# The third layer's MLP in two phases, with seven products for eight in its up half as well

## What was changed

The MLP `mlp2` is cut in two phases (`pe_two_phase`).

*Up phase.* The 4096 inner columns are 16 pairs of 128-column tiles. Pairs 0 and 1 are done as before (eight plain up tiles). Pairs 2 to 15 are each a 2 by 2 product (two halves of the 1024 inputs, two tiles, two token halves) done with seven products of 4 x 3 = 12 matmuls (`pe_up_product`). The sums of halves of `U` are made once (`dve_row_sums`, split by `act_row_sum`, `dve_row_sum`); the sums of weights for every pair on DVE (`dve_weight_sums`, four of 128x512). The products accumulate in PSUM: "6" adds to "1", "5" to "6", "3" to "5", "4" to "7", "2" starts alone; ACT copies "1", "6" and "7" out in between (`act_up_copy`), and DVE adds a copy to a bank (`dve_result`: result 11 from "1" and "2", 22 from "7" and "5", 21 from "6" and "4"; 12 is read from the bank of "3"). ACT takes relu and square. DVE makes four sums of the four results (`dve_result_sums`: S1, S3, S2, S4), and POOL stores seven 128x512 operands of every pair to DRAM. SP loads a pair's 1 MB of weights when the operands of the pair two earlier are split. `H` is stored to DRAM ahead of it, since its place is used for sums of `U`.

*Down phase.* Fourteen products (two halves of eight pairs, seven each, order "1", "7", "6", "5", "4", "3", "2" twice), each of four steps of 24 matmuls: 4 token tiles x 4 x 2 x 3 = 96 matmuls (`pe_down_product`). SP loads activations (512 KB a step, four buffers) and weights (1 MB each, sixteen in all); ACT and DVE split both in every step (128x1024 each, weights two buffers deep: `act_down_weight` waits for step g-2), and DVE makes sixteen sums of weights in each half (128x1024). After each product DVE adds four banks to `H`, which has been loaded back. In product 12 DVE and ACT do the norm of tokens 0 to 511, in product 13 the statistics of the other tiles; in product 13 the last two steps are done tile by tile, and the last tiles are scaled and gained in one DVE instruction.

POOL has no sums left in this MLP. The diff, cut:

```diff
 N_SMALL = 24
+TWO_PHASE = ("mlp2",)
+PAIRS = D_FF // (2 * P)
+PLAIN = FB // 2
+HALF_K = KT // 2
+SUPER = PAIRS // 2
...
+def result_before(what, n):
+    if what == "11":
+        return n - 2 if n >= PLAIN else None
+    at = PAIR_ORDER.index(n) - 1
+    return PAIR_ORDER[at] if at > (0 if what == "12" else -1) else None
...
+def wait_result_slot(k, on, name, what, n):
+    before = result_before(what, n)
+    if before is not None:
+        on.wait_ge(*result_stored(k, name, what, before))
+        on.wait_ge(*k.folded.at(name, "S4", before))
+    elif what in ("11", "12", "21", "22") and result_slot(what, n) < 6:
+        on.wait_ge(*k.lo.at("w", k.unit(name, 1 + result_slot(what, n) // 2).s))
...
+def pe_up_product(k, pe, on, name, p, n):
+    bank = {"1": n % 3, "6": n % 3, "5": n % 3, "3": n % 3, "7": 3 + n % 2, "4": 3 + n % 2, "2": 5 + n % 2}[p]
+    freed = {"1": (k.taken, (name, "1", n)), "2": (k.folded, (name, "11", n)), "6": (k.taken, (name, "6", n)),
+             "5": (k.folded, (name, "22", n)), "7": (k.taken, (name, "7", n)), "4": (k.folded, (name, "21", n)),
+             "3": (k.relu_done, (name, "12", n))}[p]
+    on.wait_ge(*k.lo.at("op", name, p, n))
+    if p in ("3", "5", "6", "7"):
+        on.wait_ge(*k.lo.at("us", name, p))
+    k.banks.take(on, (name, p, n), freed, slot=bank)
+    (w_hi, w_lo), (u_hi, u_lo) = ([up_weight(k, p, n, part) for part in range(2)], [up_rows(k, p, part) for part in range(2)])
+    for j in range(HALF_K):
+        m = three_passes(pe, k.psum[:, bank, :], w_hi[:, j, :], w_lo[:, j, :], u_hi[:, j, :], u_lo[:, j, :],
+                         p in ("1", "2", "7") and j == 0, j == HALF_K - 1, read_between=True)
+    m.then_inc(*k.up_done.inc(name, p, n))
...
+def pe_two_phase(k, pe, on, name, before):
+    stage = (name, 0)
+    ups = [mlp_unit(k, name, 0, "u", j) for j in range(FB)]
+    for i, c in up_order(0):
+        if (i, c) == (FB - 1, 0):
+            pe_boundary_rest(k, pe, on, before)
+        pe_up_tile(k, pe, on, stage, ups[i], i, c, before, {(0, 1): 7, (1, 1): 0}.get((i, c)))
+        k.freed[ups[i].s] = k.up_done, (stage, i, c)
+    for p in ("1", "2", "7"):
+        pe_up_product(k, pe, on, name, p, PLAIN)
+    for n in range(PLAIN, PAIRS):
+        pe_up_product(k, pe, on, name, "6", n)
+        if n + 1 < PAIRS:
+            pe_up_product(k, pe, on, name, "1", n + 1)
+        pe_up_product(k, pe, on, name, "5", n)
+        if n + 1 < PAIRS:
+            pe_up_product(k, pe, on, name, "2", n + 1)
+            pe_up_product(k, pe, on, name, "7", n + 1)
+        for p in ("4", "3") if n + 1 < PAIRS else ("3", "4"):
+            pe_up_product(k, pe, on, name, p, n)
+    for i in range(len(DOWN_ORDER)):
+        pe_down_product(k, pe, on, name, i)
...
+def act_up_weight(k, act, on, name, p, n):
+    if p in ("1", "2", "3"):
+        on.wait_ge(*k.pair_in[n % 2].at(name, n))
+    else:
+        on.wait_ge(*k.folded.at(name, "op", p, n))
+    pages = 2 if p == "3" else 1
+    if n >= PLAIN + pages:
+        on.wait_ge(*k.up_done.at(name, p, n - pages))
+    elif n > PLAIN:
+        on.wait_ge(*k.up_done.at((name, 0), 1, 1))
+    elif p == "1":
+        on.wait_ge(*k.lo.at("us", name, "5"))
+    else:
+        on.wait_ge(*k.up_done.at((name, 0), *UP_PAGE_LEFT[p]))
+    act_hi(k, act, on, up_weight(k, p, n, 0), up_source(k, p, n), "op", name, p, n)
...
+def act_up_copy(k, act, on, name, p, n):
+    t = k.act_temp.take(on, (name, p, n), (k.folded, (name, {"1": "11", "6": "21", "7": "22"}[p], n)))
+    on.wait_ge(*k.up_done.at(name, p, n))
+    act.copy(k.temp[t][:], k.bank(name, p, n)).then_inc(*k.taken.inc(name, p, n))
...
+def dve_result(k, dve, on, name, what, n):
+    copied, added = {"11": ("1", "2"), "22": ("7", "5"), "21": ("6", "4")}[what]
+    wait_result_slot(k, on, name, what, n)
+    on.wait_ge(*k.taken.at(name, copied, n))
+    on.wait_ge(*k.up_done.at(name, added, n))
+    a, b = k.temp[k.act_temp.of(name, copied, n)][:], k.bank(name, added, n)
+    dve.tensor_tensor(result(k, what, n), a, b, ALU.add).then_inc(*k.folded.inc(name, what, n))
...
+def act_two_phase(k, act, on, name, before):
+    row = lambda p, *part: act_row_sum(k, act, on, name, p, before, *part)
+    op = lambda p, n: n < PAIRS and act_up_weight(k, act, on, name, p, n)
+    copy = lambda p, n: n < PAIRS and act_up_copy(k, act, on, name, p, n)
+    result = lambda what, n: n < PAIRS and act_result(k, act, on, name, what, n)
+    for i, c in up_order(0):
+        if (i, c) == (FB - 1, 0):
+            act_boundary_rest(k, act, on, before)
+        if (i, c) == (0, 1):
+            for p in ("1", "2", "7"):
+                op(p, PLAIN)
+            row("7", 0)
+            row("7", 1)
+        act_plain_tile(k, act, on, name, i, c)
+        if (i, c) == (FB - 1, 0):
+            row("6")
+        elif (i, c) == (FB - 2, 1):
+            row("5")
+            row("3")
+    copy("1", PLAIN)
+    op("6", PLAIN)
+    for n in range(PLAIN - 1, PAIRS):
+        if n >= PLAIN:
+            if n > PLAIN:
+                result("12", n - 1)
+            op("7", n + 1)
+            copy("6", n)
+            copy("1", n + 1)
+            op("6", n + 1)
+            result("22", n)
+        op("5", n + 1)
+        op("1", n + 2)
+        result("11", n + 1)
+        op("2", n + 2)
+        copy("7", n + 1)
+        op("3", n + 1)
+        if n + 1 == PAIRS:
+            act_down_act(k, act, on, name, 0)
+            act_down_weight(k, act, on, name, 0, 0)
+            result("12", n)
+        if n >= PLAIN:
+            result("21", n)
+        op("4", n + 1)
+    act_down_act(k, act, on, name, 1)
+    for i in range(len(DOWN_ORDER)):
+        for d in range(STEPS_OF):
+            if (i, d) != (0, 0):
+                act_down_act(k, act, on, name, STEPS_OF * i + d + 1)
+                act_down_weight(k, act, on, name, i, d)
+            if i == FIRST_DONE + 1:
+                act_root(k, act, on, P, "final", d)
+            if i > FIRST_DONE and 0 <= STEPS_OF * (i - FIRST_DONE - 1) + d - 1 < TPC:
+                act_finish_rest(k, act, on, STEPS_OF * (i - FIRST_DONE - 1) + d - 1)
+    for t in range(TPC, TT):
+        act_root(k, act, on, P, "final", t)
...
+def dve_two_phase(k, dve, on, name, before):
+    row = lambda p, *part: dve_row_sum(k, dve, on, name, p, *part)
+    op = lambda p, n: n < PAIRS and dve_up_weight(k, dve, on, name, p, n)
+    sums = lambda n, *parts: n < PAIRS and dve_weight_sums(k, dve, on, name, n, *parts)
+    result = lambda what, n: n < PAIRS and dve_result(k, dve, on, name, what, n)
+    for i, c in up_order(0):
+        if (i, c) == (FB - 1, 0):
+            dve_row_sums(k, dve, on, name, before)
+            row("6")
+            dve_last_row_sum(k, dve, on, name)
+        elif (i, c) == (FB - 2, 1):
+            row("5")
+            row("3")
+        elif (i, c) == (0, 1):
+            op("1", PLAIN)
+            op("2", PLAIN)
+            sums(PLAIN, True, False)
+            op("7", PLAIN)
+            row("7", 0)
+            row("7", 1)
+    dve_result_sums(k, dve, on, name, 1)
+    sums(PLAIN, False, True)
+    op("6", PLAIN)
+    for n in range(PLAIN - 1, PAIRS):
+        if n > PLAIN:
+            dve_result_sums(k, dve, on, name, n - 1)
+        if n >= PLAIN:
+            op("7", n + 1)
+            op("6", n + 1)
+            result("22", n)
+        op("5", n + 1)
+        op("1", n + 2)
+        if n == PLAIN - 1:
+            dve_result_sums(k, dve, on, name, 0)
+        result("11", n + 1)
+        op("2", n + 2)
+        sums(n + 2)
+        op("3", n + 1)
+        if n + 1 == PAIRS:
+            dve_down_act(k, dve, on, name, 0)
+            dve_down_weight(k, dve, on, name, 0, 0)
+        if n >= PLAIN:
+            result("21", n)
+        op("4", n + 1)
+    dve_down_act(k, dve, on, name, 1)
+    dve_result_sums(k, dve, on, name, PAIRS - 1)
+    for i in range(len(DOWN_ORDER)):
+        for d in range(STEPS_OF):
+            if i == FIRST_DONE + 1 and d:
+                dve_finish_measure(k, dve, on, d)
+            if (i, d) != (0, 0):
+                dve_down_act(k, dve, on, name, STEPS_OF * i + d + 1)
+                dve_down_weight(k, dve, on, name, i, d)
+            if d == 0 and i:
+                for t in range(TPC):
+                    dve_down_add(k, dve, on, name, i - 1, t)
+                    if i == len(DOWN_ORDER) - 1:
+                        dve_half_stats(k, dve, on, TPC + t, 1, name, i - 1)
+            if i == FIRST_DONE + 1:
+                if d == 0:
+                    dve_finish_measure(k, dve, on, d)
+                dve_scale(k, dve, on, P, True, "final", d)
+            at = STEPS_OF * (i - FIRST_DONE - 1) + d - 2
+            if i > FIRST_DONE and 0 <= at < TPC:
+                dve_finish_gain(k, dve, on, at)
+            dve_down_sums(k, dve, on, name, i, d)
+    for t in range(TPC):
+        dve_down_add(k, dve, on, name, len(DOWN_ORDER) - 1, t)
```

(16 more changed lines are left out.)

## What the kernel has to compute

```python
u = _rmsnorm(h, mlp_norm_g[l])
h = h + jnp.square(jax.nn.relu(u @ w_up[l])) @ w_down[l]     # 1024 -> 4096 -> 1024
h = _rmsnorm(h, final_norm_g)
return h[:, N_META:]
```

## Where the time went without the edit

| | us |
|---|---|
| median of three runs | 3212.34 (3212.32 to 3212.93) |
| the profiled execution, its time | 3216.39 |
| its span, first to last instruction | 3214.6 |
| TensorE busy in the span | 3106.3 |
| mean granted TensorE clock | 0.991 |

### Its profile

One profiled execution on the slowest core, in us unless ns is written; L12 is line 12 of the kernel. 1 busy time (PEld: TensorE's weight loads), 2 busy tenths in 40 slices (PEclk: granted clock), 3 DMA queues, 4 the chain that ended last, 5 costly groups with the idle time before them and its releaser, 6 DMA issues.

```text
span 3214.6 us, 36325 instructions
## 1 busy us (share of the span) xinstructions
PE 3106.3 (97%) x14523; PEld 2549.7 (79%) x14523; DVE 2094.6 (65%) x2721; ACT 1283.7 (40%) x1877; POOL 917.0 (29%) x479
## 2 busy tenths in 40 slices
PE   7999999999999999999999999998988999999997
PEld 2888888778888888778788888887877788888886
DVE  4715588577777766776756565556897565555555
ACT  4411487363333333443633333326246533333332
POOL 0101234254444342403433433322001032222210
PEclk9999999999999999999999999999999999999999
DMA  7426321312322332111111111111121111111111
GB/s 235 146 99 204 96 55 49 112 33 98 105 97 100 105 105 79 36 48 32 40 53 53 53 53 53 53 53 54 40 73 60 33 53 53 53 53 53 53 59 53
DMA packets 190483, 235.73 MB, mean 73 GB/s; under 512 B 9671, under 2 KB 149562, under 8 KB 190314
## 3 DMA queue, kind: packets, MB, share of 16 engines
q1 hardware_dynamic: 173338, 172.90, 17.2%
q10 hardware_dynamic: 8352, 30.41, 2.6%
q0 software_dynamic: 8624, 30.09, 2.6%
HBM read 217.64 MB, written 15.73 MB: 73 GB/s over the span
## 4 chain that ended last, share of the span: by engine, by line
PE 77%; DVE 12%; ACT 6%; issue 3%; DMA 1%; POOL 1%; DVEq 0%; SPq 0%; ACTq 0%; POOLq 0%
PE psum L631 24%; PE psum L633 23%; PE psum L632 23%; DVE page_r L642 2%; DVE dw L3385 2%; PE psum L1346 2%; DVE small L781 2%; ACT temp L962 1%; ACT page_r L637 1%; DVE U_lo L642 1%; ACT U_hi L637 1%; DVE H L1626 1%; DMA page<-in_ada_w_dram 1%; PE psum L827 1%; PE psum L1321 1%
## 5 line engine op out<-in xcount | busy, mean ns | idle before, releaser
L631 PE MATMUL psum<-U_hi,page_r 128*128 128x512 f32 x2108 | 831.5, 394 | 23.8 <-DVE page_r L642 9.3
L633 PE MATMUL psum<-U_hi,page_r 128*128 128x512 f32 x2108 | 822.7, 390 | 0.0
L632 PE MATMUL psum<-U_lo,page_r 128*128 128x512 f32 x2108 | 822.7, 390 | 0.0
L642 DVE TENSOR_TENSOR page_r<-page,page_r 128x1024 fp32r<-128x1024 f32 x231 | 337.0, 1464 | 336.5 <-ACT page_r L637 329.7
L631 PEld LDWEIGHTS psum<-U_hi,page_r 128*128 128x128 f32 x2108 | 397.0, 188 | 120.8 <-DVE U_lo L642 19.2
L637 ACT CAST page_r<-page 128x1024 fp32r<-128x1024 f32 x322 | 335.7, 1046 | 358.0 <-DMA page<-in_mlp_w_dram 83.3
L633 PEld LDWEIGHTS psum<-U_hi,page_r 128*128 128x128 f32 x2108 | 396.8, 188 | 83.9
L632 PEld LDWEIGHTS psum<-U_lo,page_r 128*128 128x128 f32 x2108 | 397.3, 188 | 79.5
L2395 ACT ACTIVATE temp<-psum 128x512 f32<-128x512 f32 x192 | 114.5, 597 | 859.6 <-PE psum L633 815.5
L631 PE MATMUL psum<-page_r,act_page_r 128*128 128x512 f32 x1176 | 457.5, 389 | 0.0
L632 PE MATMUL psum<-page_r,act_page_r 128*128 128x512 f32 x1176 | 457.5, 389 | 0.0
(11 more groups left out here) (342 smaller groups left out, 4262.0 us busy)
## 6 DMA issues: line engine op xcount, KB each, us to landing
page<-in_mlp_w_dram SPq DMA_DIRECT2D x128, 512.0 KB, 4.0
page<-in_ada_w_dram SPq DMA_DIRECT2D x48, 512.0 KB, 4.9
page<-in_w_in_dram SPq DMA_DIRECT2D x38, 512.0 KB, 4.0
page<-in_w_up_dram SPq DMA_DIRECT2D x32, 512.0 KB, 4.0
page<-in_w_down_dram SPq DMA_DIRECT2D x32, 512.0 KB, 4.1
ada_land<-in_ada_w_dram ACTq DMA_DIRECT2D x24, 512.0 KB, 4.4
sum_page<-in_ada_w_dram ACTq DMA_DIRECT2D x12, 512.0 KB, 5.4
act_page<-in_ada_w_dram ACTq DMA_DIRECT2D x12, 512.0 KB, 9.3
```

Of the source, the lines that this page charges most:

```text
L631: pe.matmul(out, l_hi, r_hi, start=start, stop=False, skip_group_check=read_between)
L632: pe.matmul(out, l_hi, r_lo, start=False, stop=False, skip_group_check=read_between)
L633: return pe.matmul(out, l_lo, r_hi, start=False, stop=stop, skip_group_check=read_between)
L642: return dve.tensor_tensor(lo, src, hi.bitcast(F32), ALU.subtract).then_inc(*k.lo.inc(*key))
```

## On the chip

The kernel now needs 0.7% less time.

The changed kernel takes 3189.47 us (median of 4 runs, 3187.2 to 3195.5) for 3212.64 before (3212.32 to 3214.64): a ratio of 0.993, interval 0.9912 to 0.9947, 23.2 us less. The profiled execution took 3187.2 us with a span of 3185.4; that of before had 3214.6, so the spans differ by 29.2.

The account below looks back on a forecast made before the run. PE's matmuls were taken as the bound, 0.226 us each. Terms -43.4, -1.3, +11.1, +2.0, +2.1, +6.25 and +4.35 gave -18.9 us, so a median of 3193 us; range 3177 to 3210, two in ten left out.

Parts of the forecast that it names:

- The matmuls: Whole MLP: 2712 matmuls for 2904, 192 less at 0.226 us each, -43.4 us.
- The up loop: Up-phase cycle: chain from "5" to the copy of "6" takes 15.5 us against PE's 16.3; margin 0.85, no stall.
- The rival that the chain paces the loop: Up loop: PE waits for the copy of "6" before "5"; gain gone from 1.45 us over; chance 0.14.
- VectorE's prices: DVE operations: 1.23 us for 128x1024 and 0.69 for 128x512 with POOL only issuing DMAs; 1.43 would cost some 8 us.
- The start: First pairs after the plain tiles: waits at "6" (4.4) and "5" (5.7), together 11.1 us, plus 2.0 for the clock.
- Between the phases: Last pair, 15: "5" waits 1.0 for the copy of "6", "3" waits 1.1 for 22; 2.1 us.
- Down step 1: Start of down phase: 4.25 us late behind 21 and sums of pair 15, then splits; 2.0 more for the clock.
- The down phase's end: Products 12 and 13: statistics, adds, gains and a late weight page cost 2.25, 0.75 and 1.35 us; sum 4.35.
- The stores: POOL's 256 KB stores: 2.3 us each, freeing their slots some 3 us ahead in the up loop.
- The tail: After PE's last slot: last gain 6.6 us behind for 7.9, -1.3; store and end behind it stay.
- seams of only 10 us: Rival on the seams: they hide more than counted, 10 us of stalls instead of 25.8, giving 3178; chance 0.18.
- a down phase at VectorE's pace: Rival: down-step splits pass PE's 5.43 us, giving 3200 to 3221; chance 0.08 together with the longer-pitch rival.

Follow-up runs that it names:

- e3: Changed kernel with product "4" run once more per pair into a free bank, 168 matmuls more; 3228.22 us, ratio 1.0041.
- e1: Changed kernel with one dummy 128x512 VectorE operation per up-loop cycle, between the weight sums and the split of "3"; 3188.88 us.
- e2: Changed kernel with three dummy 128x512 VectorE operations per up-loop cycle, between the weight sums and the split of "3"; 3206.35 us.
- e4: Changed kernel with one dummy 128x512 POOL subtraction after each store of pairs 2 to 15; 3267.69 us, ratio 1.0163.
- e5: Changed kernel with a buffer of its own for result 11 of pair 2, so it waits for no store; 3194.36 us.
- e6: As e5, with VectorE's sums of pair 0 also moved behind the split of "4"; 3187.93 us.
- e8: Changed kernel with VectorE's sums of pair 15 moved behind the splits for step 1 of the down phase; 3189.05 us.
- e9: As e8, with both engines also taking the weight of down step 1 ahead of the activations of step 2; 3185.03 us.
- e10: Changed kernel with norm statistics behind the splits in products 12 and 13, gains and half statistics one step later; 3188.1 us.
- e7: As e6, also copy of "1" and casts of "6", "5", "1" ahead of ScalarE's last two plain tiles, sums of pair 1 behind splits; 3193.32 us.
- e11: Changed kernel with all the edits of e5 to e10 at once, none new; 3191.03 us, ratio 0.9924.
- e12: Changed kernel with e7's start, e9's down phase, earlier copy of "6" of pair 2, fixed copy buffers, no tenth store semaphore; 3183.52 us.

## Review

### Why the prediction was right, step by step

**The matmuls** (-43.4): right. 192 less, each on the path (e3), pitch 0.2267.

**The up loop** (no stall, margin 0.85): right. In one cycle of the changed kernel "5" ends where the next product starts, the next copy of "6" ends at 2716.66, and the next "5" follows:

```profile
2701.30 0.39 PE L669 MATMUL psum<-U_hi,page_r 128*128 128x512 f32 x1
...
2716.08 0.58 ACT L2950 COPY temp<-psum 128x512 f32<-128x512 f32 x1
...
2717.62 0.39 PE L669 MATMUL psum<-row_sum,page_r 128*128 128x512 f32 x1
```

That is 15.4, for 15.5 worked out, and the stations on the way fit too (7.6 and 11.4, for 7.6 and 11.3). e1 and e2 put the margin at about 0.8. The rival that the chain paces the loop had the right place and point: e2 is that case.

**VectorE's prices** (0.69 and 1.23): right; the 56 activation splits of the down phase mean 1.222. That 1.43 was POOL's doing was only argued then. e4 shows for 128x512 that POOL's operations lengthen VectorE's. This agrees with the section of the Trainium skill that the prediction named (SBUF — State Buffer, "SBUF: two separate sides"), by which a VectorE operation with two SBUF inputs and a GpSimd one that reads SBUF don't run at once, and the second waits: 0.69 and 1.05 make 1.64 here.

**The start** (11.1, and 2.0 for the clock): the places right, the sizes somewhat high. "1" and "7" have no wait (0.5 each said); "6" 3.77 for 4.4. "5" waits 3.69 where 5.7 stood, but the first dip, which the prediction had under this wait, cost 1.9 just before: 5.6. The second dip cost 1.7. In all 3.77 + 3.69 + 1.9 + 1.7 = 11.1 for 13.1. Of the causes, the prediction named the store of 11 of pair 0 for "5"; that is 1.6 of the 3.69 (e5), and the rest goes with the sums of pair 0 (e6), which it doesn't name there.

**Between the phases** (2.1): 0.77 + 0.97 = 1.74.

**Down step 1** (4.25, and 2.0 for the clock): 3.98 and 1.9. The size was right, but by luck, for the cause was wrong. The step that failed is "then DVE the sums of its results (2.9), the next split (1.2) and the weight's (1.2)": with the sums moved the wait stays (e8). In its place ScalarE holds the weight's cast behind that of activations whose load has not landed; and with this order mended the loads alone still cost 3.5 us in three waits (e9). The prediction let "loads of the sums" run beside PE's work and priced none here.

**The down phase's end** (4.35): 1.62 + 1.31 + 1.04 = 3.97. The sum is nearer than its parts (2.25, 0.75 and 1.35). In the changed kernel VectorE has no pause of over 0.4 from 3125.9 to 3143.3, with the statistics ahead of the splits, as the prediction had it; that they alone cause the first wait isn't shown, since e10 put another chain in their place.

**The stores** (2.3 us each, "some 3 us ahead"): too cheap. In the MLP they land at a median of 5.9; the 1 MB loads were right (6.2 for 6.3). DMA issues from 2520 to 3185 (count, KB, median us):

```profile
act_page<-d_act_mlp SPq DMA_DIRECT2D x56, 512.0 KB, 3.6
d_act_mlp<-page POOLq DMA_DIRECT2D x111, 256.0 KB, 5.9
pair_raw<-in_w_up_dram SPq DMA_DIRECT2D x14, 1024.0 KB, 6.2
```

Why they take longer than the 2.3 isn't shown; the other transfers and the stores ahead in the same queue are both possible. It cost nothing in the loop. VectorE waited for a store once, at result 11 of pair 2:

```profile
2596.11 0.69 DVE L2960 TENSOR_TENSOR page<-temp,psum 128x512 f32<-128x512 f32 x1 [1.48 <-DMA d_act_mlp<-page]
```

**The tail** (-1.3, "what lies behind (store, end) stays"): the tail -1.85. The second half failed: 5.05 us less lie behind. It is no part of what the change computes. Without it the median would be some 3194.5 (an estimate: 3189.47 + 5.05), so the forecast of 3193 doesn't owe its nearness to it.

The measured seams, 11.1 + 1.74 + 5.9 + 3.97 = 22.7 for 25.8, with -43.4 make -20.7; the MLP shows -19.3. The 1.4 between is about what five short waits cost beyond their listed length by e2 (5 x 0.3 = 1.5, an estimate). Against the medians, -18.9 stands for -23.2: the MLP -19.3, tail and end -6.9, and what single executions differ by (the MLP's beginning alone spreads over 5.3).

Of the other rivals, seams of only 10 us are out (22.7), and so are a down phase at VectorE's pace (no wait of PE from 2869 to 3131) and a longer pitch (0.2267).

What stays open: why the end of the program is long or short. The four kernels with a tenth store semaphore (e5, e6, e7, e11) had 8.6, all with nine (the changed kernel, e1 to e4, e8 to e10, e12) 1.7, so it goes with the semaphore and not with the buffer or the order. But before, which has none of the ten and 31 DMA semaphores fewer than the changed kernel in all, had 6.8, so the wait doesn't simply grow with their number, and nothing in the records says what PE's queue does in that time.

### What to carry to other kernels

Where one engine is busy throughout, count its instructions at the pitch that the rows show, then walk the longest chain of the others once round the loop and keep its margin beside PE's time: both came out within 2%. A wait at a seam is rarely removed by moving the instruction at which it shows: look at what the in-order engine does next behind it, since here three moves of one wait gave 4 of 11 us, reordering could not help where loads set the pace (step 1), and an order changed on one engine alone can close a new chain with the next (e10). Compare a local gain by the stage's own length as well as by the total, because the end of the program can swallow it.

### What the runs showed of the hardware

- A VectorE operation with two SBUF inputs of 128x512 takes 0.69 alone and 1.64 with a POOL operation of 1.05 beside it.
- After a wait of 3.7 to 4.0 us PE's clock is at 0.50 for some 2 to 4 us, and each time 1.7 to 1.9 us are lost. Behind waits of 1.0 to 1.8 (e2, e9) it stayed at 1.00; behind the 2.13 of e5 and the 2.64 of e4 it fell to 0.50.
- A 256 KB store took 5.9 us to land in this stage (median of 111), for 2.3 (ten stores) in the kernel before.
- SyncE's wait at the end of the program took 1.7, 6.8 or 8.6 us; one more DMA semaphore for a store 600 us earlier went with 8.6 for 1.7.
